# Rotary embedding: the swap of halves by a permutation matmul instead of by DMA

**Profiler page.** One profiled execution on the slowest core, in us unless ns is written; L12 is line 12 of the kernel. 1 busy time (PEld: TensorE's weight loads), 2 busy tenths in 40 slices (PEclk: granted clock), 3 DMA queues, 4 the chain that ended last, 5 costly groups with the idle time before them and its releaser, 6 DMA issues.

```text
span 1474.1 us, 19961 instructions
## 1 busy us (share of the span) xinstructions
PE 1439.6 (98%) x7898; PEld 1150.2 (78%) x7898; DVE 816.3 (55%) x1391; ACT 604.6 (41%) x1091; POOL 126.3 (9%) x108
## 2 busy tenths in 40 slices
PE   7999999999999999999999999999999999999997
PEld 6777777787778888888876777786778888888886
DVE  3545555555674343444477766656564763664453
ACT  4644455542363232323334755325443441442234
POOL 0000000012200000000111000410020110110012
PEclk9999999999999999999999999999999999999998
DMA  6222222113223222232223222100232322222211
GB/s 244 77 82 91 79 86 72 65 62 103 100 72 115 86 100 101 92 107 87 100 104 115 87 72 70 47 31 16 86 114 73 114 100 96 91 100 100 91 66 58
DMA packets 40204, 130.92 MB, mean 89 GB/s; under 512 B 4784, under 2 KB 5168, under 8 KB 40112
## 3 DMA queue, kind: packets, MB, share of 16 engines
q1 hardware_dynamic: 40112, 129.65, 25.3%
HBM read 124.92 MB, written 4.19 MB: 88 GB/s over the span
## 4 chain that ended last, share of the span: by engine, by line
PE 88%; DVE 4%; ACT 3%; issue 2%; DMA 1%; POOL 1%; SPq 0%; POOLq 0%; DVEq 0%; ACTq 0%
PE bank L1213 85%; PE bank L1216 3%; ACT Fm L1596 2%; DVE Fm L2029 1%; DVE Fm L1928 1%; DVE Wlo L1928 1%; ACT Whi L1596 1%; DMA Fm<-in_relb_dram 1%; POOL Fm L2511 1%; DMA Wraw<-in_w_in_dram 0%; SPq L2596 0%; DVE Fm L1936 0%; DVE sm L1932 0%; POOL Xf L2511 0%; DVE sm L1936 0%
## 5 line engine op out<-in xcount | busy, mean ns | idle before, releaser
L1213 PE MATMUL bank<-Rm,Whi 128*128 128x512 f32 x2816 | 874.4, 392 | 5.9 <-DVE Rm L1936 3.6
L1213 PEld LDWEIGHTS bank<-Rm,Whi 128*128 128x128 f32 x2816 | 531.6, 189 | 117.1 <-DVE Rm L1936 5.4
L1213 PE MATMUL bank<-Rm,Wlo 128*128 128x512 f32 x1408 | 566.0, 402 | 12.5 <-DVE Rm L1928 8.5
L1928 DVE TENSOR_TENSOR Wlo<-Wraw,Whi 128x1024 fp32r<-128x1024 f32 (+1 forms) x224 | 283.9, 1271 | 161.7 <-ACT Whi L1596 161.1
L1213 PEld LDWEIGHTS bank<-Rm,Wlo 128*128 128x128 f32 x1408 | 265.8, 189 | 76.3 <-issue 20.5
L1596 ACT ACTIVATE Whi<-Wraw 128x1024 fp32r<-128x1024 f32 (+1 forms) x224 | 232.3, 1041 | 211.8 <-PE bank L1213 204.6
L1213 PE MATMUL bank<-Xr,Whi 128*128 128x512 f32 x736 | 226.7, 389 | 0.0
L2511 POOL TENSOR_TENSOR Fm<-Fm 128x512 f32<-128x512 f32 (+1 forms) x86 | 112.7, 1319 | 787.7 <-ACT Fm L1596 486.9
L1213 PEld LDWEIGHTS bank<-Xr,Whi 128*128 128x128 f32 x736 | 138.1, 188 | 28.7
L1596 ACT ACTIVATE Fm<-bank 128x512 f32<-128x512 f32 (+4 forms) x200 | 92.6, 483 | 152.6 <-PE bank L1213 107.9
L1928 DVE TENSOR_TENSOR Fm<-Fm,bank 128x512 f32<-128x512 f32 (+2 forms) x118 | 76.0, 664 | 122.4 <-PE bank L1213 122.1
(11 more groups left out here) (100 smaller groups left out, 726.0 us busy)
## 6 DMA issues: line engine op xcount, KB each, us to landing
Wraw<-in_w_in_dram SPq DMA_DIRECT2D x68, 512.0 KB, 3.3
Wraw<-in_w_ff_dram SPq DMA_DIRECT2D x64, 512.0 KB, 3.2
Wraw<-in_w_up_dram SPq DMA_DIRECT2D x44, 512.0 KB, 3.2
Wraw<-in_w_o_dram SPq DMA_DIRECT2D x16, 512.0 KB, 3.2
Wraw<-in_w_down_dram SPq DMA_DIRECT2D x16, 512.0 KB, 3.2
Wraw<-in_w_ab_dram SPq DMA_DIRECT2D x8, 512.0 KB, 3.3
Wraw<-in_w_down_end_dram SPq DMA_DIRECT2D x8, 384.0 KB, 2.8
Fm<-in_x_dram SPq DMA_DIRECT2D x8, 256.0 KB, 6.7
```

What stands on the lines that cost most here:

```text
L1213: return e.matmul(o, l, r, start=first, stop=last)
L1928: return e.tensor_tensor(o, x, y, op)
```

**Timings so far.**

- time, median of 3 runs: 1472.81 us (1470.4 to 1475.87)
- profiled execution: time, span: 1475.87 us, 1474.1 us
- granted TensorE clock, mean: 0.994 of full speed
- busy: TensorE (PE): 1439.6 us, 98%
- busy: VectorE (DVE): 816.3 us, 55%
- busy: ScalarE (ACT): 604.6 us, 41%
- busy: GpSimd (POOL): 126.3 us, 9%
- DMA: 130.92 MB, mean 89 GB/s
- chain that ended last: PE 88%, DVE 4%, ACT 3%, issue 2%, DMA 1%, POOL 1%

**Reference program.**

```python
def partial_rope(t, cos, sin):
    half = ROT_DIM // 2          # ROT_DIM = 16
    tf = t.astype(jnp.float32)
    t1 = tf[..., :half]
    t2 = tf[..., half:ROT_DIM]
    out = jnp.concatenate([t1 * cos - t2 * sin, t1 * sin + t2 * cos, tf[..., ROT_DIM:]], axis=-1)
    return out.astype(t.dtype)
...
        qb = partial_rope(q_b.reshape(b, s, 2 * H_B, HEAD_DIM), cos, sin).reshape(b, s, H_B, 2, HEAD_DIM)
        kb = partial_rope(k_b.reshape(b, s, 2 * H_B, HEAD_DIM), cos, sin).reshape(b, s, H_B, 2, HEAD_DIM)
```

**Change tried.** The exchange of the halves, with its sign, is made by a matmul with a constant 128x128 matrix of 0, 1 and -1 (`perm`) into a bank of ring T, in plain f32. VectorE multiplies that bank by the sine table and adds; GpSimd makes the product with the cosine table. The four DMAs for each query and key, 32 in all, go away, and so does the sign that was put into the sine table. The matmul and the products of one panel are emitted after the fourth slice of the next one, through `later`. The constants grow by one 128x128 matrix (64 KB).

```diff
+    for base in (0, 64):
+        for m in range(8):
+            c[base + m + 8, C_PERM, base + m] = -1.0
+            c[base + m, C_PERM, base + m + 8] = 1.0
...
     for u in range(4, 8):
-        q = project("w_in", 8 + u, STEPS_B)
-        do("ropein", q)
-        do("ropeswap", q)
-        k = project("w_in", 12 + u, STEPS_B)
-        do("ropein", k)
-        do("ropeswap", k)
-        do("rope", q)
+        n = project("w_in", 8 + u, STEPS_B)
+        do("ropein", n)
+        later.append(lambda n=n: do("rope", n))
+        n = project("w_in", 12 + u, STEPS_B)
+        do("ropein", n)
+        later.append(lambda n=n: do("rope", n))
         n = project("w_in", 16 + u, STEPS_B)
         do("plain", n)
-        do("rope", k)
         later.append(lambda u=u: start(side, unit_b, u))
...
-           "feat": "T", "obank": "O", "vtok": "O", "means": "O", "lnrows": "O", "rmsrows": "O",
+           "rope": "T", "feat": "T", "obank": "O", "vtok": "O", "means": "O", "lnrows": "O", "rmsrows": "O",
...
+                elif what == "rope":                                   # TensorE
+                    n, = i
+                    w.wait_ge(SG["ropein"], at("ropein", n))
+                    bank_free("rope", n)
+                    w.wait_ge(SG["consts"], 80)
+                    mm(bank("rope", n), perm, F(rope_home(n))).then_inc(SG["permuted"], 1)
...
-                    act(F(SIN), F(SIN), ACT.Sin, scale=small("freq", 1)).then_inc(SG["a_small"], 1)
+                    act(F(SIN), F(SIN), ACT.Sin).then_inc(SG["a_small"], 1)
...
                     f, g = F(HOMES[u][j]), F(39 + at("rope", n) % 2)   # VectorE
-                    w.wait_ge(*sig("cos", "cos"))
-                    r = at("rope", n)
-                    w.wait_ge(SG[f"swapped{r % 2}"], 64 * ((r + 1) // 2))
-                    tt(g, g, F(SIN), ALU.mult).then_inc(SG["ropesin"], 1)
-                    tt(f, f, F(COS), ALU.mult).then_inc(SG["ropecos"], 1)
+                    w.wait_ge(SG["permuted"], at("rope", n))
+                    w.wait_ge(*sig("sin", "sin"))
+                    tt(g, bank("rope", n), F(SIN), ALU.mult).then_inc(SG["ropesin"], 1)
                     w.wait_ge(SG["ropesin"], at("rope", n))
                     w.wait_ge(SG["ropecos"], at("rope", n))
                     tt(f, f, g, ALU.add).then_inc(SG["roped"], 1)
...
+                elif what == "rope":                                   # GpSimd
+                    n, = i
+                    f = F(rope_home(n))
+                    w.wait_ge(SG["permuted"], at("rope", n))
+                    w.wait_ge(*sig("cos", "cos"))
+                    tt(f, f, F(COS), ALU.mult).then_inc(SG["ropecos"], 1)
...
-                elif what == "ropeswap":                               # SyncE's DMA queue
-
-                    n, = i
-                    r = at("ropeswap", n)
-                    w.wait_ge(SG["ropein"], at("ropein", n))
-                    if r < 3:
-                        w.wait_ge(*sig("sin", "sin"))
-                    else:
-                        w.wait_ge(SG["roped"], r - 2)
-                    f, g = F(rope_home(n)), F(39 + r % 2)
-                    for to, of in ((0, 8), (8, 0), (64, 72), (72, 64)):
-                        dma(SG[f"swapped{r % 2}"], g[to:to + 8, :], f[of:of + 8, :])
```

More of the change, by code:

```diff
@@ L30 @@
 NROW = 4 * 64 + 8
-C_ID, C_MEAN, C_ONE, C_DIAG = range(4)
+C_ID, C_PERM, C_MEAN, C_ONE, C_DIAG = range(5)
 G_TRI, G_BLK, G_H0, G_H1, G_INC, G_ID, G_LEV = range(7)
@@ L40, in shape_constants @@
     f = np.arange(128)[None, :]
-    c = np.zeros((128, 4, 128), np.float32)
+    c = np.zeros((128, 5, 128), np.float32)
     c[:, C_ID] = p == f
+    for base in (0, 64):
+        for m in range(8):
+            c[base + m + 8, C_PERM, base + m] = -1.0
+            c[base + m, C_PERM, base + m + 8] = 1.0
     c[:, C_MEAN] = 1.0 / D
@@ L69, in shape_constants @@
     inv = (np.float32(500000.0) ** (-np.arange(0, 16, 2, dtype=np.float32) / np.float32(16))).astype(np.float32)
-    freq = np.stack([np.where(d < 16, inv[d % 8], np.float32(0)), np.where(d < 8, -1, 1)], 1).astype(np.float32)
+    freq = np.where(d < 16, inv[d % 8], np.float32(0)).astype(np.float32)[:, None]
     return c.reshape(128, -1), g.reshape(128, -1), strips.reshape(128, -1), freq
@@ L825 @@
 _at = 0
-for _name, _n in (("soft", 96), ("freq", 2), ("lam", 8), ("lt", 128), ("sub", 1), ("half", 16), ("warm", 1), ("ss", 32),
+for _name, _n in (("soft", 96), ("freq", 1), ("lam", 8), ("lt", 128), ("sub", 1), ("half", 16), ("warm", 1), ("ss", 32),
                   ("ln", 32), ("rms", 16), ("cw", 48), ("rn", 32), ("ba", 32), ("bet", 16), ("al", 16), ("e1", 16),
@@ L873, in build @@
         Wlo = sb("Wlo", [128, HL, 1024], F32R)
-        CC = sb("CC", [128, 4, 128])
+        CC = sb("CC", [128, 5, 128])
         par = sb("par", [128, NP])
@@ L884, in sig @@
             return SG[shared], value
-        ident, mean_m, ones, diagm = (CC[:, i, :] for i in (C_ID, C_MEAN, C_ONE, C_DIAG))
+        ident, perm, mean_m, ones, diagm = (CC[:, i, :] for i in (C_ID, C_PERM, C_MEAN, C_ONE, C_DIAG))
         x2_dram = a["x2_scratch"]
@@ L1073, in let_go @@
                 return [(SG["pt"], at(*item))]
+            if kind == "rope":
+                return [(SG["ropesin"], at(*item))]
             if kind == "feat":
@@ L2617, in sync_engine @@
                 elif what == "freq":
-                    dma(SG["consts"], small("freq", 0, 2), a["freq"])
+                    dma(SG["consts"], small("freq"), a["freq"])
                     dma(SG["consts"], F(COS).bitcast(I32), a["positions"].partition_broadcast(128))
-                elif what == "ropeswap":
-                    n, = i
-                    r = at("ropeswap", n)
-                    w.wait_ge(SG["ropein"], at("ropein", n))
-                    if r < 3:
-                        w.wait_ge(*sig("sin", "sin"))
-                    else:
-                        w.wait_ge(SG["roped"], r - 2)
-                    f, g = F(rope_home(n)), F(39 + r % 2)
-                    for to, of in ((0, 8), (8, 0), (64, 72), (72, 64)):
-                        dma(SG[f"swapped{r % 2}"], g[to:to + 8, :], f[of:of + 8, :])
                 elif what == "strip":
```

**Estimate beforehand.** The prediction took TensorE to bound the kernel. Its terms: 1472.8 + 8.6 (matmuls) - 1.5 (waits recovered) + 0.8 (new waits) = 1480.7 us, range 1476.5 to 1486.

**Outcome.** Change in run time: +0.58%.

The changed kernel takes 1480.68 us (median of 5 runs, 1478.32 to 1483.44) against 1472.81 us (median of 5 runs taken with them). The ratio is 1.0058 with a 95% interval of 1.0045 to 1.0072, which is 6.6 to 10.6 us more. Its profiled execution took 1480.5 us with a span of 1478.5 us.

The account below looks back on a forecast made before the run.

Parts of the forecast that it names:

- TensorE bounds the stage, so its work lengthens the whole: Whole kernel: TensorE is busy 1439.6 of 1474.1 us, so work added to its queue lengthens the total, whatever other engines gain.
- A matmul costs 1.07 us, eight cost 8.6: TensorE in the rotation stage: eight added f32 permutation matmuls, sized from score pairs, lie wholly on the path, adding 8.6 us.
- About 1.5 us come back from the transfers: Rotation stage: TensorE's waits of 0.41 and 1.12 us, blamed on a late bias strip and VectorE's rotation, mostly go.
- New waits cost 0.8 us, from GpSimd's product and from the bank: Each rotation: VectorE's sum waits for GpSimd's slower product, and permuted rows hold a transpose bank; 0.1 us each, 0.8 together.
- Each matmul costs 0.6 us in the gaps before f32 work, 3 us of waits go, and the total is 1474.6 us: Rival in the rotation stage: matmuls fill gaps before f32 switches, earlier bias strip helps; no real difference (within 0.5%: 0.38).

**Why the total was right and three of its terms were not.**

**The main cause.** The kernel got slower by 7.9 us (ratio 1.0058, interval 1.0045 to 1.0072) because eight f32 matmuls of 128x128 by 128x512 were put on TensorE, which is busy for 98% of the span, in exchange for transfers that TensorE had hardly waited for. Eight such matmuls whose result nobody reads, added to the kernel before, make the stretch of the trace that holds all eight rotations 6.97 us longer (107.97 us for 101.00). The whole change makes it 9.12 us longer (110.12 us). Another cost is the place of the rotation in the middle of the next panel: with matmul, products and sum moved to the panel's end the stretch took 108.48 us, 1.64 us less. The removed transfers are worth 1.53 us by themselves (99.47 us without them), but not on top of that: with the unread matmuls, and the transfers still there, the same waits at the third of the four units shrank already (0.41 us to none before the 384-column score pair, 1.12 to 0.41 us before the transposes), and 1.54 us came back there. So the 6.97 us are 8.5 us at the matmuls, waits before them included, less these 1.54.

**"TensorE bounds the stage, so its work lengthens the whole": right.** The page after has TensorE at 98% as before. In the changed kernel's timeline TensorE's lag behind the kernel before grows by 0.85 to 0.92 us at six of the eight matmuls and stays after the last one: the first load of the feed-forward weights is 9.4 us later.

**"A matmul costs 1.07 us, eight cost 8.6": too high.** The size was taken from pairs of 64-row score matmuls, 0.22 us for each 128 columns. The slope was right: cut to 128 columns a matmul holds the queue for 0.31 instead of 0.95 us, which is 0.21 us for each 128 columns. What was too high is the fixed part, 0.1 us where the sum had 0.19. And part of the 0.95 us is no extra time. Six of the eight stand directly ahead of other f32 work, where the queue leaves fp32r anyway: at the four of these that no wait disturbs the lag grows by 0.85 to 0.87 us, at the two that stand between fp32r matmuls by 0.90 and 0.92. As a term of the sum that is about 7.0 us. The Trainium skill (FP8 and Floating Point Precision, TensorE Precision Notes) says that true FP32 takes four passes through the array. The trace agrees roughly: 384 columns fewer saved 0.64 us of each matmul, so 512 columns are 0.85 us, 3.7 times the 0.23 us that one of the kernel's fp32r matmuls with 512 columns takes from start to start.

**"About 1.5 us come back from the transfers": right by itself, wrong in this kernel.** The prediction took two waits of TensorE (0.41 us for VectorE, 1.12 us for an eviction) for the work of a late bias strip and of VectorE's rotation between softmax pieces. With the transfers alone removed from the kernel before, the bias strip of the third unit was masked 6.8 us earlier and the stretch was 1.53 us shorter, though VectorE's rotation stayed where it was. In the changed kernel only about 0.5 us of this arrives. TensorE no longer waits 0.41 us before the 384-column pair, but the pair still holds 0.30 us more than an undisturbed one, and the wait of 1.12 us before the transposes that follow stays, at 1.11 us: the rotation that now stands ahead of the softmax (next point) holds the same eviction up. With the rotation at the panel's end TensorE no longer waited there.

**"New waits cost 0.8 us, from GpSimd's product and from the bank": too small, and mostly from other causes.** The new waits come to 2.6 us: the lag grew by 1.70 us around the first matmul and by 2.70 us around the fourth, where an undisturbed one takes 0.88. The bank has a small part in it: after each of these two, four transposes take 0.82 us instead of 0.66, 0.3 us in all, and they follow VectorE's read of the bank (with the matmul cut to 128 columns they wait 1.38 us for it). Two other causes are behind the rest. One is that a matmul in the middle of the next panel reads what ScalarE evicts only then: TensorE waited 0.41 us before the first one, and with unread matmuls at these places, and VectorE in its old order, 0.41 and 0.40 us before the first and fourth. The other is the order on VectorE. The rotation stood behind the softmax of a step; now it stands ahead of it. In the changed kernel (VectorE and ScalarE):

```profile
128.74 0.68 DVE L1939 TENSOR_TENSOR Fm<-bank,Fm 128x512 f32<-128x512 f32 x1
...
130.08 0.69 DVE L1939 TENSOR_TENSOR Fm<-Fm 128x512 f32<-128x512 f32 x1 [0.65 <-POOL Fm L2520]
130.69 0.16 DVE L2047 RECIPROCAL sm<-sm 128x2 f32<-128x2 f32 x1
...
136.04 0.60 ACT L1608 ACTIVATE Fm<-Fm,sm 128x384 f32<-128x384 f32 x1
...
136.64 0.57 ACT L1608 ACTIVATE Fm<-bank 128x512 f32<-128x512 f32 x1
```

and in the kernel before, at the same step:

```profile
130.63 2.08 DVE L1928 TENSOR_TENSOR Fm<-Fm 128x512 f32<-128x512 f32 x3
...
131.37 0.60 ACT L1596 ACTIVATE Fm<-Fm,sm 128x384 f32<-128x384 f32 x1
...
131.97 0.58 ACT L1596 ACTIVATE Fm<-bank 128x512 f32<-128x512 f32 x1
```

Before, the softmax of 384 columns was handed to ScalarE first and the 2.08 us of the rotation ran beside it. ScalarE evicted the panel at 131.97, 2.97 us after the transposes at 129.00, and TensorE went on without a wait. After, the two VectorE instructions and the wait between them come first, the exponentials follow later, and the same eviction comes 3.69 us after the transposes at 132.95. The permutation matmul, which reads what was evicted, waits 1.12 us, 0.72 us more than the unread one that had VectorE's old order. Another 0.31 us goes inside the score pair ahead of these transposes. With the cosine product back on VectorE this wait was 1.13 us and the stretch the same within 0.13 us, so GpSimd is not the cause. With the rotation at the panel's end this wait was gone. The same order delays the softmax at the third unit. Against the kernel with the unread matmuls the two places make up most of the difference of 2.15 us: the lag grows by 1.17 us more around the fourth matmul, and 1.01 us less comes back at the third unit.

**"Each matmul costs 0.6 us in the gaps before f32 work, 3 us of waits go, and the total is 1474.6 us", the strongest way to another outcome: ruled out.** The undisturbed matmuls cost 0.85 to 0.92 us each, and the unread ones alone brought 1479.57 us.

**Together.** Predicted: 8.6 - 1.5 + 0.8 = 7.9 us. Measured in the stretch: 5.25 us at six undisturbed matmuls, 1.70 us around the first, 2.70 us around the fourth, and 0.53 us recovered at the third unit, 9.12 us; term by term 7.0 - 0.5 + 2.6. That TensorE's added work sets the outcome was right. That the total of 1480.7 us met the median of 1480.68 so closely is luck: the error in the matmuls (1.6 us too much) ran against those in the other two (1.0 and 1.8 us too little), and the medians lie 7.9 us apart where the stretch has 9.12; the interval of 6.6 to 10.6 us holds both.

**What the matmul's length is worth here.** Cut to 128 columns in the middle of the panel, it gave back 0.99 of 5.1 us. The same cut gave back 3.91 us where nobody read the result, and 3.54 us with the rotation at the panel's end. In the middle of the panel a short matmul uncovers two other waits, 1.38 us twice for the bank and 0.6 us twice for the softmax, 4 us in all, most of which the long matmul hides. So the costs of the matmul and of its readers don't simply add. GpSimd's cosine product has a part in the wait for the bank: beside it VectorE's split of a weight panel, which stands ahead of the bank's reader, took 1.99 us instead of 1.23. How much a shorter full rotation would bring (for instance in fp32r parts) was not tried.

**What to carry to other kernels.**

Before work is moved from an engine or a queue with room onto the one that bounds the kernel, look in the trace for the wait that the old way causes there: here it was 1.5 us, and matmuls of 7 us were paid for it. When an instruction of the helper engine is moved in the order, look at what then stands behind it, for here moving the rotation back gave 1.6 us, as much as the removed transfers were worth. And a shortened piece of work shows its full worth only if the bounding engine doesn't find another wait behind it; an unread copy of the work measures its price without the readers.

**What was not expected of the hardware.**

With the permutation matmul cut to 128 columns, VectorE's split of a weight panel, two operands of 1024 columns, took 1.99 us when GpSimd's product of two SBUF operands had started 0.35 us ahead of it, and 1.23 us where no such product ran first. In the changed kernel with the full matmul the order was the other way round, and there GpSimd's product took 2.07 instead of 1.3 us:

```profile
102.14 1.23 DVE L1939 TENSOR_TENSOR Wlo<-Wraw,Whi 128x1024 fp32r<-128x1024 f32 x1 [2.80 <-ACT Whi L1608]
...
102.42 2.07 POOL L2520 TENSOR_TENSOR Fm<-Fm 128x512 f32<-128x512 f32 x1 [16.66 <-PE bank L1218]
```

So in these two places the one that started first kept its time and the other one paid about 0.8 us. The Trainium skill (SBUF — State Buffer, Who interferes with whom) states such a rule: a VectorE instruction with two SBUF inputs and a GpSimd instruction that reads SBUF contend, and the order of issue decides which one is blocked. Both traces agree with it.
